# First MLP column blocks moved among the sample tile's score steps in a fused decoder layer

## The edit

On TensorE the transposes of the first two normed tiles come earlier, in banks 3 and 5, and the 256-column halves of column blocks 0 to 3 are spread among the sample tile's score steps; the third tile's transposes stand behind the last scores, with the 256-column halves of blocks 4 and 5 behind them, and then the 128-column rest of all six. The waits of `up_begin` are split over its blocks accordingly. On VectorE the second tile's residual and norm come before steps of tile 15's HGRN2 recurrence, and on ScalarE the order of squares, casts, copies and reciprocal roots follows. The third hunk's removed `up_begin` and its replacement are shown whole.

```diff
--- before.py
+++ after.py
@@ -392,7 +392,7 @@
 
         def tr_bank(b, l):
 
-            return 4 if b == 0 and l == 1 else 7
+            return (3, 5, 7)[l] if b == 0 else 7
 
 
 
@@ -910,11 +910,11 @@
                 t = first[b] + l
                 pe.wait_ge(v_h2, t + 1)
                 if b == 0 and l == 0:
+                    pe.wait_ge(v_qkT, 16)
+                elif b == 0 and l == 1:
+                    pe.wait_ge(v_ATh, 16)
+                elif b == 0:
                     pe.wait_ge(v_t1h, 16)
-                elif b == 0 and l == 1:
-                    pe.wait_ge(v_ktmh, NT)
-                elif b == 0:
-                    pe.wait_ge(a_h2T, 1)
                 else:
                     pe.wait_ge(a_h2T, t)
                 if b >= 1:
@@ -959,28 +959,24 @@
                     mm = pe.matmul(ps[7][:, 0:256], lhsT=ones[0:2, :], rhs=epsr[0:2, 1, 256 * s:256 * s + 256], start=False, stop=True)
                 mm.then_inc(p_sss, 1)
 
-            def up_begin():
-
-                pe.wait_ge(d_w[0], 16)
-                pe.wait_ge(v_x1, first[1])
-                pe.wait_ge(a_h2T, 2)
-                pe.wait_ge(v_qkT, NT)
-                pe.wait_ge(v_ktmh, NT)
-                pe.wait_ge(v_ATh, NT)
-                pe.wait_ge(v_Sh, 32)
-                for c0, c1 in ((0, 256), (256, 384)):
-                    if c0:
-                        pe.wait_ge(a_h2T, 3)
-                    for f in range(EARLY):
-                        if f == 4:
-                            pe.wait_ge(d_w[1], 16)
-                        for kc in range(8):
-                            mm = pe.matmul(ps[up_bank(0, f)][:, c0:c1], lhsT=wup[f // 4][:, kc, (f % 4) * 128:(f % 4 + 1) * 128],
-                                           rhs=h2T[:, kc, c0:c1], start=kc == 0, stop=kc == 7)
-                        if c0:
-                            mm.then_inc(p_up, 1)
-                        elif f == 2:
-                            h2_transposes(0, 2)
+            def up_begin(f, c0, c1):
+
+                if c0 == 0 and f == 0:
+                    pe.wait_ge(d_w[0], 16)
+                    pe.wait_ge(v_x1, first[1])
+                    pe.wait_ge(a_h2T, 2)
+                elif c0 == 0 and f >= 3:
+
+                    pe.wait_ge((v_qkT, v_ktmh, v_ATh)[f - 3], NT)
+                elif c0 and f == 0:
+                    pe.wait_ge(a_h2T, 3)
+                if f == 4:
+                    pe.wait_ge(d_w[1], 16)
+                for kc in range(8):
+                    mm = pe.matmul(ps[up_bank(0, f)][:, c0:c1], lhsT=wup[f // 4][:, kc, (f % 4) * 128:(f % 4 + 1) * 128],
+                                   rhs=h2T[:, kc, c0:c1], start=kc == 0, stop=kc == 7)
+                if c0:
+                    mm.then_inc(p_up, 1)
 
             def up(b):
                 n = 128 * len(BLOCKS[b])
@@ -1058,18 +1054,29 @@
             out_ret(15)
             update_hg(15, 0)
             first_out_proj(2, 0)
+            h2_transposes(0, 0)
             sums_ret(15)
+            first_out_proj(2, 1)
             out_hg(15)
             update_hg(15, 1)
-            first_out_proj(2, 1)
+            h2_transposes(0, 1)
             sums_hg(15)
+            up_begin(0, 0, 256)
+
+            pe.wait_ge(a_h2T, 1)
             qk_transposes(16)
-            h2_transposes(0, 0)
+            up_begin(1, 0, 256)
             kt_transposes(16)
+            up_begin(2, 0, 256)
             scores_ret(16)
+            up_begin(3, 0, 256)
             scores_hg(16)
-            h2_transposes(0, 1)
-            up_begin()
+            h2_transposes(0, 2)
+            up_begin(4, 0, 256)
+            up_begin(5, 0, 256)
+            pe.wait_ge(v_Sh, 32)
+            for f in range(EARLY):
+                up_begin(f, 256, 384)
             for b in range(NB):
                 up(b)
                 down(b)
@@ -1366,13 +1373,13 @@
             state_ret(15)
             v.wait_ge(d_mc, 16)
             normed_residual(0, 0)
+            residual(0, 1)
             state_hg(15, 0)
             gated_ret(15)
-            residual(0, 1)
+            normed_residual(0, 1)
             state_hg(15, 1)
+            residual(0, 2)
             gated_hg(15)
-            normed_residual(0, 1)
-            residual(0, 2)
             copy_qkT(16)
             copy_ktmh(16)
             mask_ret(16)
@@ -1690,13 +1697,13 @@
 
             norm2(0, 0)
             square_ret(15)
+            norm2(0, 1)
             cast_hg(15, 0)
-            norm2(0, 1)
+            copy_h2T(0, 0)
+            rstd_ret(15)
             square_hg(15)
-            rstd_ret(15)
+            copy_h2T(0, 1)
             rstd_hg(15)
-            copy_h2T(0, 0)
-            copy_h2T(0, 1)
             norm2(0, 2)
             copy_h2T(0, 2)
             for b in range(NB):
```

## The computation

```python
h = rmsnorm(x, norm_mix_w)
rq, rk, rv, rg, hq, hf, hi, hg = split(h @ w_in)        # 8 column blocks of 512
o_r, s_ret = chunk_gla(rotary(rq), rotary(rk) * 128**-0.5, rv, log_gamma, s_ret)
f = lb + (1 - lb) * sigmoid(hf)
o_h, s_hg = chunk_gla(silu(hq) * 128**-0.5, 1 - f, hi, log(f), s_hg)
o = concat(head_rmsnorm(o_r) * silu(rg), head_rmsnorm(o_h) * silu(hg))
x = x + o @ w_out
x = x + square(relu(rmsnorm(x, norm_ffn_w) @ w_up)) @ w_down     # 1024 -> 4096 -> 1024
y = rmsnorm(x, final_norm_w)
```

## Where the time went without the edit

| what | value |
|---|---|
| time, median of 3 runs | 944.72 us (944.43 to 946.03) |
| profiled execution, its own time | 942.61 us |
| its span on the slowest core (core 3) | 941.1 us |
| spans of the 8 cores | 933.6 to 941.1 us |
| TensorE busy | 880.6 us (94%) |
| VectorE, ScalarE, GpSimd busy | 425.8, 445.9, 293.3 us |

### Its profile

How to read it: one execution, slowest core, us unless ns; L and a number is a source line. 1 busy time by engine, 2 the same in 40 slices (tenths; PEclk the granted TensorE clock), 3 DMA queues, 4 the chain that set the end, 5 groups by cost and what they waited for, 6 DMA issues and landing times.

```text
span 941.1 us, 18127 instructions; the slowest of 8 cores (933.6 to 941.1 us)
## 1 busy us (share of the span) xinstructions
PE 880.6 (94%) x5986; PEld 522.3 (56%) x5986; DVE 425.8 (45%) x634; ACT 445.9 (47%) x819; POOL 293.3 (31%) x307
## 2 busy tenths in 40 slices
PE   2568999999999999799999999999999999999996
PEld 2226666666676666465446544654456445644762
DVE  3372666767666666521225322541166225621512
ACT  4355877777777764542126412551254124521421
POOL 0020556555644454233005310441045103610220
PEclk9778999999999999899999999999999999999999
DMA  8972299999995008658456984599459954884792
GB/s 249 335 252 83 33 145 122 144 127 132 144 115 107 7 1 265 229 179 288 170 215 224 295 312 175 187 307 350 140 184 301 335 192 171 287 300 163 233 334 98
DMA packets 36989, 186.56 MB, mean 198 GB/s; under 512 B 4514, under 2 KB 6818, under 8 KB 22436
## 3 DMA queue, kind: packets, MB, share of 16 engines
q1 hardware_dynamic: 32020, 166.54, 52.7%
q0 software_dynamic: 4880, 18.88, 16.7%
HBM read 186.45 MB, written 36.70 MB: 237 GB/s over the span
## 4 chain that ended last, share of the span: by engine, by line
PE 75%; DMA 8%; issue 5%; DVE 5%; ACT 5%; POOL 1%; SPq 1%; DVEq 0%; ACTq 0%; POOLq 0%
PE ps L1033 25%; PE ps L1013 24%; PE ps L713 8%; PE ps L905 5%; PE ps L723 5%; DMA wf<-w_in 4%; DMA xt<-x 3%; PE ps L978 1%; PE ps L880 1%; POOL Sr L604 1%; PE ps L924 1%; PE ps L719 1%; PE ps L949 1%; DVE rt L1171 1%; DVE rt L1170 1%
## 5 line engine op out<-in xcount | busy, mean ns | idle before, releaser
L1033 PE MATMUL ps<-wring,aT 128*128 128x512 bf16 x1088 | 240.1, 379 | 0.0
L1013 PE MATMUL ps<-h2T,wring 128*128 128x384 bf16 (+1 forms) x1488 | 233.7, 317 | 0.0
L684 POOL TENSOR_TENSOR aT<-rl 128x384 bf16<-128x384 f32 (+1 forms) x96 | 83.7, 873 | 367.5 <-ACT rl L1679 367.1
L1013 PEld LDWEIGHTS ps<-h2T,wring 128*128 128x128 bf16 x1488 | 144.3, 98 | 81.5
L1033 PEld LDWEIGHTS ps<-wring,aT 128*128 128x128 bf16 x1088 | 105.9, 98 | 125.3
L1679 ACT ACTIVATE rl<-ps 128x384 f32<-128x384 f32 (+1 forms) x192 | 89.6, 473 | 141.5 <-PE ps L1013 137.6
L723 PE MATMUL ps<-win,ogT 128*128 128x512 bf16 x544 | 136.7, 398 | 16.0 <-ACT win L1445 8.5
L713 PE MATMUL ps<-ogT,win 128*128 128x256 bf16 x1024 | 126.1, 279 | 13.8 <-ACT win L1445 6.1
L713 PEld LDWEIGHTS ps<-ogT,win 128*128 128x128 bf16 x1024 | 99.8, 100 | 33.1 <-issue 19.0
L1332 DVE TENSOR_TENSOR aT<-rl 128x384 bf16<-128x384 f32 (+1 forms) x96 | 61.7, 646 | 116.6 <-ACT rl L1679 115.7
L723 PEld LDWEIGHTS ps<-win,ogT 128*128 128x128 bf16 x544 | 51.5, 101 | 79.7 <-issue 29.2
(11 more groups left out here) (153 smaller groups left out, 1107.6 us busy)
## 6 DMA issues: line engine op xcount, KB each, us to landing
wring<-wu_s SPq DMA_DIRECT2D x48, 1024.0 KB, 5.2
wring<-wd_s SPq DMA_DIRECT2D x48, 1024.0 KB, 8.9
wf<-w_in SPq DMA_DIRECT2D x16, 1024.0 KB, 11.9
xt<-x SPq DMA_DIRECT2D x17, 512.0 KB, 18.8
Xb<-x SPq DMA_DIRECT2D x17, 512.0 KB, 10.1
y<-Xb SPq DMA_DIRECT2D x17, 512.0 KB, 9.2
wu_s<-w_up POOLq DMA_DIRECT2D x8, 1024.0 KB, 21.2
wd_s<-w_down POOLq DMA_DIRECT2D x8, 1024.0 KB, 40.3
```

Of the source, the lines that this page charges most:

```text
L684: g.tensor_tensor(out=aT[:, f, 0:n], in0=rl[m % 4][:, 0:n], in1=rl[m % 4][:, 0:n], op=ALU.mult).then_inc(g_aT, 1)
L1013: mm = pe.matmul(ps[bank][:, 0:n], lhsT=wup[w % NR][:, kc, (f % 4) * 128:(f % 4 + 1) * 128], rhs=h2T[:, kc, 0:n], start=kc == 0, stop=kc == 7)
L1033: mm = pe.matmul(ps[2 * l + half], lhsT=aT[:, 4 * q + f, l * 128:(l + 1) * 128], rhs=wdn[w % NR][:, f, half * 512:(half + 1) * 512], start ...
```

## Measured

The kernel needs nearly the same time, 0.28% less.

| | before | with the change |
|---|---|---|
| time, median of 9 runs each on one chip | 944.72 us | 942.44 us |
| ratio to before | | 0.9972, 95% interval 0.9960 to 0.9983 |
| profiled execution, its own time | 942.61 us | 941.86 us |
| its span on the slowest core | 941.1 us (core 3) | 940.3 us (core 4) |
| TensorE, VectorE, ScalarE busy | 880.6, 425.8, 445.9 us | 881.3, 425.9, 445.7 us |

The account below looks back on a forecast made before the run. TensorE was held bound by others at the mixer-to-MLP passage, idling behind small steps: about 7 us with the clock. Waits left 3.7 us gained, with some 2 us at risk from the clock: 941.4 us, range 939.4 to 944.3 us.

Parts of the forecast that it names:

- TensorE idles at the passage, and the clock adds to it: From mixer to MLP, TensorE idles 4.54 us from 385 to 393 us; the clock fall costs some 2.6 us; together about 7 us.
- The filled blocks bring the gain: The first column blocks, about 0.9 us each, fill TensorE's waits between the sample tile's scores; the work is moved, not removed.
- TensorE waits for the second tile's copy, and the first block starts near 387.7 us: Copy comes behind a cast, a first copy, two rstd steps and a square on ScalarE; block 0 starts near 387.7 us.
- The third tile's norm behind the last mask costs some 2 us: VectorE norms the third tile behind the last mask, 1.28 us; its transposes wait some 2 us more, until about 395 us.
- The up projection behind the passage goes on near 400.2 us: The rest of the up projection starts near 400.2 us instead of 403.87 us, 3.7 us gained.
- 395 us and 1.8 and 2.9 us: Third tile's transposes wait until about 395 us; then two blocks, 1.8 us, and 48 narrow matmuls, about 2.9 us.
- A lowered clock takes some 2 us, nearly as likely as not: If one of TensorE's new waits lowers its clock, some 2 us of the 3.7 us gained are lost.
- If both waits lower the clock it ends slower, near 946 us: Six wide blocks and the narrow ones would run at half speed; with the displaced scan's delay, about 946 us.
- A displaced scan delays the sample tile: In the slower case, a displaced scan also delays the sample tile; no size of its own, part of about 946 us.
- the gain reaches the end: Behind the passage the MLP keeps TensorE busy, so what is gained should reach the end.

## Review

### Why the prediction was right in its time and wrong in one of its reasons

It said 941.4 us, 3.3 us less than before, in a range of 939.4 to 944.3 us; 942.44 us was measured, 2.3 us less by the medians and about 2.6 us by the ratio of 0.9972 (0.9960 to 0.9983). The main cause is that the second tile of the MLP's first block is ready earlier: VectorE norms it sooner, and TensorE transposes it and ScalarE copies it ahead of the sample tile's scores instead of behind them. Counted from the first matmul of the output projection, on the slowest core, its copy ends after 17.4 us instead of 22.6 us, and the first column block, which waits for it, starts after 17.6 us instead of 23.2 us. With the new orders and early transposes, but the column blocks put back behind the scores, the kernel reaches 0.9977 (0.9966 to 0.9987), nearly all of the gain; with the early transposes and the blocks among the scores, but VectorE and ScalarE in their old orders, it is slower than before, 1.0029 (1.0017 to 1.0041).

The passage, in what follows, is the stretch from that first matmul of the output projection to the first matmul of column block 6, where the regular up projection begins. In the profiled executions it took 31.7 to 34.4 us on the eight cores before, 32.8 us on average, and 29.8 to 33.0 us with the change, 31.2 us on average.

- **TensorE idles at the passage, and the clock adds to it: right, but sized from one core.** The prediction put idle time and clock together at about 7 us on the slowest core, whose clock was down to 0.50 when the MLP began. The passage took 34.1 us on that core and 31.7 to 31.8 us on four others, where the first 24 MLP matmuls ran at the full clock, in 2.78 instead of 5.28 us.
- **The filled blocks bring the gain: wrong.** The prediction let the first column blocks fill the waits between the sample tile's scores and let that be the gain. They do fill them, but each stands ahead of a score step in TensorE's order, so the scores, their masks and the third tile's norm come later; the norm started 23.4 us into the passage with the blocks among the scores and 21.7 us with them behind. With the blocks behind, the passage took 31.0 us on average, with them among the scores 31.2 us. With the blocks the clock stayed up on three of eight cores, without them it fell on all, in one profiled execution each; that this and the later norm about cancel is inferred from these rows and was not tried apart. The sum came out near all the same, because it was added up from the second tile's copy and the third tile's norm, which do set the time.
- **TensorE waits for the second tile's copy, and the first block starts near 387.7 us: right.** That is 17.9 us into the passage; it was 17.6 us on all 8 cores, against 23.1 to 23.8 us before.
- **The third tile's norm behind the last mask costs some 2 us: right.** The wait was 2.31 us. With the norm put ahead of the two masks it was gone, and the passage fell from 29.8 to 27.8 us on cores whose clock stayed up. It is the longest wait that TensorE is left with behind the first column block.
- **The up projection behind the passage goes on near 400.2 us: right where the clock stays up.** That is 30.4 us into the passage; it was 29.8 us on the three cores without a fall, 31.4 to 33.0 us on the others. The terms themselves, 395 us and 1.8 and 2.9 us, add up to 399.7 us; the sum leaves 0.5 us without a name.
- **A lowered clock takes some 2 us, nearly as likely as not: right in kind, too small in the forecast.** In the profiled execution it fell on five of eight cores: not at all on three (29.8 us), once on three (31.4 to 31.5 us), twice on two (33.0 us). One fall cost about 1.65 us, read from the same 64 matmuls, 4.59 us at the full clock and 6.24 us across a fall. The forecast took off 0.4 us for it (3.7 us gained, 3.3 us forecast). The time is that of the slowest of eight cores, which is likelier than the others to be one whose clock fell: here it was one with two falls, and its passage was 33.0 us, only 1.1 us less than the 34.1 us of the slowest core before. The 3.7 us had been counted from a core that lost its clock late to one that keeps it; as the size of the gain they are too much, and the range was wide enough to hold the difference.
- **If both waits lower the clock it ends slower, near 946 us: wrong in its size.** Both did on two cores, and their passage of 33.0 us was still shorter than the 34.1 us of the slowest core before. The low clock did not last over all blocks, as had been assumed: on the slowest core the first took 1.86 us, the second 1.43 us, the next two 1.04 us each.
- **A displaced scan delays the sample tile: it is not in the diff.** No hunk moves a scan, so this term had nothing to rest on.

That the gain reaches the end was right: behind the passage the slowest core took 537.2 us before and 537.4 us after.

Not settled is how the gain divides between VectorE's order, ScalarE's order and the earlier transposes. They were not tried apart, and they form a chain: the transposes of the second tile wait for its norm and the copy for the transposes.

### What to carry to other kernels

Where several engines hand small steps to each other, list for each wait what ends it, and ask of every instruction that is moved into a gap what stands behind it in the same engine's order: work put into a gap can push out the step that ends the next gap, as the column blocks here pushed out the third tile's norm by 1.7 us. Making an input ready earlier was then worth more than filling the gap. A step that does not need the chain's results, such as the norm of a later tile, may belong ahead of those that do: here that took away a wait of 2.31 us and made one of 0.57 us. Read a passage on all cores before taking its price from the slowest, which may carry a clock fall that the others do not.

### What the runs showed of the hardware that was not expected

The same program on eight cores loses the clock at different moments of the same passage, here the stretch from the first matmul of the output projection to the first of column block 6. In the kernel before, TensorE's clock fell late on four cores, the slowest among them, and early on the other four, among the output projection. Windows of core 5 before the change (us; busy us and instructions of TensorE, its weight loads, VectorE, ScalarE, GpSimd; granted TensorE clock; DMA share; GB/s):

```profile
380.00:384.00 4.00, 4.00 (x24) 2.15 (x23) 3.43 (x5) 2.60 (x7) 1.80 (x1) 0.57 1.00 340
384.00:388.00 4.00, 1.65 (x24) 1.19 (x21) 2.54 (x5) 2.16 (x3) 2.39 (x3) 1.00 0.90 313
388.00:392.00 4.00, 2.98 (x28) 2.51 (x29) 1.28 (x1) 1.90 (x5) 0.00 (x0) 1.00 0.04 13
```

The granted clock was 0.57 on average from 380 to 384 us and back at 1.00 from 384 us on, although TensorE then idled 2.35 of the next 4 us and another 1.02 us behind that. The early fall cost the passage nothing that is seen: the first column block starts 23.1 us into it on this core and 23.2 us on the slowest one, because both wait there for the second tile's copy. Its first 24 MLP matmuls took 2.78 us, against 5.28 us on the slowest core. The Trainium skill ("TensorE: Matmul & The Clock Gate", section "What's actually happening") says that the low clock is the default and that activity releases it. The rows agree in so far as every fall in these passages came after a stretch in which TensorE had stood idle, and the clock came back while it worked; they add that the same idle stretch lowers the clock on one core and not on another, which moved the passage by up to 2.7 us before and 3.2 us after.
